# Head of a hybrid decoder step: the first weight group by row blocks, side loads from SyncE, x copied by two engines, squares added by VectorE, the 64-row tile second

### Which function is being tuned?

```python
u = x @ w_in                                     # (320,1024) @ (1024,2560)
xa, gate_b, gate_c, xl, gl = split(u)            # 5 groups of 512 columns
ya = gate_b * dwconv3(gate_c * xa)
xc = dwconv4(xl) + conv_b_b
h = RG_LRU(xc, h0, lru_wa, lru_wi, lru_lambda)   # scan over positions
yb = h * gelu(gl)
mix = concat(rms(ya), rms(yb)) @ w_out
x = layer_norm(2**0.25 * x + mix)
logits = x @ router_w + router_b                 # 32 experts, the best 4 of each row
x = layer_norm(2**0.25 * x + moe(x))             # exp_w_gate/up/down: 32 x 3 x (1024,1024) f32
```

### What does the change do?

The first column group of `w_in` comes as eight row blocks of 256 KB, each with a semaphore, and its product runs over the row blocks outside and the four column tiles inside, in four banks. The first halves of `xT` are copied by VectorE and the second ones by ScalarE. ScalarE issues the 13 parameter loads only; SyncE issues the others, between the ring's. The squares for the two RMS norms are added over the four column tiles by VectorE, so that TensorE's sum over partitions takes 3 products in place of 12. Conv half, layer norm and router go in the tile order 0, 2, 1, and the states are transposed and sent after the router's last logits.

```diff
+FIRST_BANKS = (4, 5, 6, 7)
+NORM_ORDER = (0, 2, 1)
...
@@ SyncE
                 if i == 0:
-                    first_col += 2 * P
-                    sp.dma_start(ring[:, s, :].rearrange("p (c n) -> p c n", n=CW)[:, :, 0:2 * P],
-                                 w_in_v[:, :, g * CW:first_col]).then_inc(S["first_cols"], 16)
+                    for c in range(CH):
+                        sp.dma_start(group[:, c, :], w_in_v[:, c, g * CW:(g + 1) * CW])\
+                            .then_inc(first_rows[c] if c < CH - 1 else slot_loaded[s], 16)
+                    continue
                 if i == 1:
                     sp.wait_ge(S["params_in"], 16 * 11)
...
+            sp.wait_ge(S["bd_zero"], 1)
+            for dst, name in ((wa_bd, "lru_wa"), (wi_bd, "lru_wi")):
...
+            for i in range(3):
+                for m in range(2):
+                    sp.dma_start(bias_raw[i * NE:(i + 1) * NE, m, :], biases[m]).then_inc(S["bias_in"], 16)
             for s in range(3):
                 sp.dma_start(ring[:, s, :], slot_src(s, 0)).then_inc(slot_loaded[s], 16)
+            sp.dma_start(router_w[:, :, :], a["router_w"][0].rearrange("(c p) e -> p c e", p=P))\
...
@@ ScalarE
+            for t in range(3):
+                act.wait_ge(S["xt_psum"], t + 1)
+                if t < 2:
+                    s_.copy(xT[:, 4:8, t * P:(t + 1) * P], bank[2 * t + 1][:, :].rearrange("p (c n) -> p c n", c=4))\
+                        .then_inc(S["xt_act"], 1)
...
-            s_.activation(tmp[:, :, 0:T], plain_a[:, :, 0:T], ACT.Square).then_inc(S["sqa_ok"], 1)
+            s_.activation(tmp[:, :, 0:T], plain_a[:, :, 0:T], ACT.Square).then_inc(S["squared"], 1)
...
-            for t, (t0, n) in enumerate(TILES):
-                act.wait_ge(S["var_ok"], t + 1)
+            for i, t in enumerate(NORM_ORDER):
+                n = TILES[t][1]
+                act.wait_ge(S["var_ok"], i + 1)
...
-            logit_parts(0)
-            x1t(1)
-            logit_parts(1)
-            x1t(2)
-            logit_parts(2)
+            logit_parts(NORM_ORDER[0])
+            for t in NORM_ORDER[1:]:
+                x1t(t)
+                logit_parts(t)
+            send_states()
...
@@ VectorE
-            v.tensor_tensor(sq, mixT[:, CT:CH, :], mixT[:, CT:CH, :], ALU.mult).then_inc(S["sqb_ok"], 1)
+            settle(v.tensor_tensor(sq, mixT[:, CT:CH, :], mixT[:, CT:CH, :], ALU.mult))
+            v.reduce_sum(sq_sum[:, 0, :], sq.rearrange("p c t -> p t c"), AX.X).then_inc(S["sqb_ok"], 1)
...
             gated_a(3)
+            dve.wait_ge(S["squared"], 1)
+            v.reduce_sum(sq_sum[:, 1, :], sq.rearrange("p c t -> p t c"), AX.X).then_inc(S["sqa_ok"], 1)
...
-            residual(1)
-            affine(x, 1, P, "centred_ok", 1, "rstd_ok", x1_ok[1])
-            residual(2)
-            affine(x, 2, UT, "centred_ok", 2, "rstd_ok", x1_ok[2])
+            for i, t in enumerate(NORM_ORDER[1:]):
+                residual(t)
+                affine(x, t, TILES[t][1], "centred_ok", i + 1, "rstd_ok", x1_ok[t], NORM_ORDER)
...
@@ TensorE
                 for t, (t0, n) in enumerate(TILES):
-                    for j in range(CT):
-                        last = mm(bank[7][0:n, col + t:col + t + 1], tmp[:, j, t0:t0 + n], ones[:, 0:1],
-                                  start=j == 0, stop=j == CT - 1)
+                    last = mm(bank[7][0:n, col + t:col + t + 1], sq_sum[:, col // 3, t0:t0 + n], ones[:, 0:1],
+                              start=True, stop=True)
...
+            for c in range(CH):
+                pe.wait_ge(first_rows[c] if c < CH - 1 else slot_loaded[first_slot], 16)
+                for j in range(CT):
+                    last = mm(bank[FIRST_BANKS[j]][:, 0:T], w[:, c, j * P:(j + 1) * P], xT[:, c, :],
+                              start=c == 0, stop=c == CH - 1)
+                    if c == CH - 1:
+                        last.then_inc(S["proj_done"], 1)
+                if c == 3:
+                    by_channel()
...
-            for t in range(3):
-                if t:
-                    pe.wait_ge(S["lru_left"], (None, 1, 3)[t])
+            for i, t in enumerate(NORM_ORDER):
+                if i:
+                    pe.wait_ge(S["lru_left"], 3)
                 out_product(t, CONV_BANKS[t], 0, 3).then_inc(S["out_psum"], 1)
...
+            x1t(first)
+            router(first)
+            x1t(second)
+            logit_sum(first)
+            router(second)
+            logit_sum(second)
+            states_rows()
+            x1t(third)
+            router(third)
+            logit_sum(third)
```

More of the change, by code:

```diff
@@ L128, in hybrid_layer @@
         states_out = carve(OUTS, CW)
+        sq_sum = carve(P, 2, T)
         mixT = sb("mixT", [P, CH, T])
@@ L174, in hybrid_layer @@
         S = {n: sem(n) for n in (
-            "first_cols params_in gatew_in router_in ln1_in ln2_in "
+            "params_in gatew_in router_in ln1_in ln2_in "
             "ident_ok four_ok consts_ok pads_ok bd_zero hist_ok "
-            "xt_psum xt_dve chan_psum chan_ok lam_abs lam_exp lam_w lam_ln lam_ok "
+            "xt_psum xt_dve xt_act chan_psum chan_ok lam_abs lam_exp lam_w lam_ln lam_ok "
             "proj_done xl_ok gl_ok c_ok bank_dve plain_ok xc_ok gates_psum sig_ok gelu_in gelu_t ath_ok one_m mult_ok "
-            "x_scaled h_ok sqb_ok rmsb_psum rmsb_in rmsb_ok yb_ok conv_ok gained_ok sqa_ok rmsa_psum rmsa_in rmsa_ok "
+            "x_scaled h_ok sqb_ok rmsb_psum rmsb_in rmsb_ok yb_ok conv_ok gained_ok squared sqa_ok rmsa_psum rmsa_in rmsa_ok "
             "cv_ok states_ok states_psum states_sb states_dma "
@@ L191, in hybrid_layer @@
         x_in, x1_ok, ln2_ok = ([sem(f"{n}{t}") for t in range(3)] for n in ("x_in", "x1_ok", "ln2_ok"))
+        first_rows = [sem(f"first_rows{c}") for c in range(CH)]
         half_used = [sem(f"half_used{m}") for m in range(3)]
@@ L225, in _ @@
             for i, (g, s) in enumerate(IN_GROUPS[:3]):
-                first_col = g * CW
+                group = ring[:, s, :].rearrange("p (c n) -> p c n", n=CW)
                 if i == 0:
-                    first_col += 2 * P
-                    sp.dma_start(ring[:, s, :].rearrange("p (c n) -> p c n", n=CW)[:, :, 0:2 * P],
-                                 w_in_v[:, :, g * CW:first_col]).then_inc(S["first_cols"], 16)
+                    for c in range(CH):
+                        sp.dma_start(group[:, c, :], w_in_v[:, c, g * CW:(g + 1) * CW])\
+                            .then_inc(first_rows[c] if c < CH - 1 else slot_loaded[s], 16)
+                    continue
                 if i == 1:
                     sp.wait_ge(S["params_in"], 16 * 11)
-                sp.dma_start(ring[:, s, :].rearrange("p (c n) -> p c n", n=CW)[:, :, first_col - g * CW:CW],
-                             w_in_v[:, :, first_col:(g + 1) * CW]).then_inc(slot_loaded[s], 16)
+                sp.dma_start(group, w_in_v[:, :, g * CW:(g + 1) * CW]).then_inc(slot_loaded[s], 16)
+            sp.wait_ge(S["bd_zero"], 1)
+            for dst, name in ((wa_bd, "lru_wa"), (wi_bd, "lru_wi")):
+                for odd in range(2):
+                    sp.dma_start(dst[64 * odd:64 * odd + 64, :, 64 * odd:64 * odd + 64],
+                                 a[name][0].rearrange("(j two) i o -> two i j o", two=2)[odd])\
+                        .then_inc(S["gatew_in"], 16)
+            for i in range(3):
+                for m in range(2):
+                    sp.dma_start(bias_raw[i * NE:(i + 1) * NE, m, :], biases[m]).then_inc(S["bias_in"], 16)
             for s in range(3):
                 sp.dma_start(ring[:, s, :], slot_src(s, 0)).then_inc(slot_loaded[s], 16)
+            sp.dma_start(router_w[:, :, :], a["router_w"][0].rearrange("(c p) e -> p c e", p=P))\
+                .then_inc(S["router_in"], 16)
+            sp.dma_start(router_b[:, :], a["router_b"].partition_broadcast(P).rearrange("p o n -> p (o n)"))\
+                .then_inc(S["router_in"], 16)
+            for v, name in ((ln_g, "ln1_g"), (ln_b, "ln1_b")):
+                sp.dma_start(v[:, :], a[name].partition_broadcast(P).rearrange("p o n -> p (o n)"))\
+                    .then_inc(S["ln1_in"], 16)
             for i, (g, s) in enumerate(IN_GROUPS[3:]):
@@ L375, in _ @@
             act.dma_start(params[ROW_H0:ROWS, :], a["state_lru_h"][0]).then_inc(S["params_in"], 16)
[L376 to L392, removed]
+            for t in range(3):
[3 more added lines that the diff above has]
+                        .then_inc(S["xt_act"], 1)
+                else:
+                    s_.copy(xT[:, 4:8, 2 * P:T], bank[5][:, 0:256].rearrange("p (c n) -> p c n", c=4))\
+                        .then_inc(S["xt_act"], 1)
             act.wait_ge(S["lam_abs"], 1)
@@ L400, in _ @@
                 act.wait_ge(S["proj_done"], j + 1)
-                s_.copy(xl_pad[:, j, HIST:S0], bank[j][:, 0:SEQ])
+                s_.copy(xl_pad[:, j, HIST:S0], bank[FIRST_BANKS[j]][:, 0:SEQ])
```

(135 more changed lines are left out.)

### What did one profiled run look like?

One profiled execution on the slowest core, in us unless ns is written; L12 is line 12 of the kernel. 1 busy time (PEld: TensorE's weight loads), 2 busy tenths in 40 slices (PEclk: granted clock), 3 DMA queues, 4 the chain that ended last, 5 costly groups with the idle time before them and its releaser, 6 DMA issues.

```text
span 1140.2 us, 13605 instructions
## 1 busy us (share of the span) xinstructions
PE 1083.8 (95%) x5219; PEld 434.1 (38%) x5220; DVE 373.6 (33%) x802; ACT 198.1 (17%) x322; POOL 19.0 (2%) x45
## 2 busy tenths in 40 slices
PE   7999969999999999999999999999999999999993
PEld 5776433333333333333333333333333333333330
DVE  4526385222222222222222222222222222222225
ACT  1152050111111111111111111111111111111111
POOL 1001000000000000000000000000000000000001
PEclk9999978999999999999999999999999999999997
DMA  9923237999999589999999999999999999999991
GB/s 290 408 95 139 87 116 273 427 428 429 429 428 429 248 326 427 430 427 430 428 427 431 426 430 426 429 429 426 432 426 429 429 427 430 428 429 428 428 416 46
DMA packets 39177, 423.78 MB, mean 372 GB/s; under 512 B 5835, under 2 KB 8011, under 8 KB 14590
## 3 DMA queue, kind: packets, MB, share of 16 engines
q1 hardware_dynamic: 36112, 421.15, 88.3%
q10 hardware_dynamic: 3054, 2.48, 0.8%
HBM read 422.19 MB, written 1.42 MB: 372 GB/s over the span
## 4 chain that ended last, share of the span: by engine, by line
PE 65%; DMA 30%; DVE 2%; ACT 1%; issue 1%; SPq 0%
PE bank L1141 41%; DMA ring<-in_exp_w_up 29%; PE bank L990 8%; PE bank L1177 5%; PE bank L1094 3%; PE bank L1010 3%; PE bank L1111 1%; ACT area L529 1%; PE bank L1198 1%; DMA ring<-in_w_in 1%; PE bank L1153 1%; PE bank L1165 0%; PE bank L1103 0%; PE bank L971 0%; DVE area L888 0%
## 5 line engine op out<-in xcount | busy, mean ns | idle before, releaser
L1141 PE MATMUL bank<-ring,area 128*64 128x512 f32 x3168 | 711.6, 597 | 20.0 <-DMA ring<-in_exp_w_up 11.3
L1141 PEld LDWEIGHTS bank<-ring,area 128*64 128x64 f32 x3168 | 222.9, 137 | 462.9 <-issue 422.2
L888 DVE TENSOR_TENSOR area<-bank,area 128x512 f32<-128x512 f32 (+1 forms) x204 | 128.2, 683 | 408.2 <-PE bank L1177 407.7
L1177 PE MATMUL bank<-area 64*128 64x512 f32 (+1 forms) x396 | 98.8, 615 | 0.8 <-ACT area L535 0.8
L990 PE MATMUL bank<-xT,ring 128*128 128x320 f32 x320 | 89.6, 441 | 2.8 <-DMA ring<-in_w_in 2.8
L902 DVE TENSOR_SCALAR area<-bank 128x512 f32<-128x512 f32 x33 | 22.8, 691 | 179.3 <-PE bank L1141 179.3
L525 ACT ACTIVATE area<-area 128x512 f32<-128x512 f32 x33 | 20.8, 631 | 305.3 <-DVE area L896 305.3
L990 PEld LDWEIGHTS bank<-xT,ring 128*128 128x128 f32 x320 | 61.8, 194 | 28.9 <-issue 4.4
L527 ACT COPY area<-bank 128x512 f32<-128x512 f32 x33 | 19.4, 587 | 260.0 <-PE bank L1094 260.0
L1094 PE MATMUL bank<-area,member 128*64 128x512 bf16 x528 | 62.6, 378 | 0.0
L535 ACT COPY area<-bank 128x512 f32<-128x512 f32 x33 | 19.3, 585 | 212.4 <-PE bank L1141 212.4
(11 more groups left out here) (219 smaller groups left out, 380.0 us busy)
## 6 DMA issues: line engine op xcount, KB each, us to landing
ring<-in_exp_w_gate SPq DMA_DIRECT2D x64, 2048.0 KB, 20.3
ring<-in_exp_w_up SPq DMA_DIRECT2D x64, 2048.0 KB, 20.9
ring<-in_exp_w_down SPq DMA_DIRECT2D x64, 2048.0 KB, 19.3
ring<-in_w_in SPq DMA_DIRECT2D x4, 2048.0 KB, 19.9
ring<-in_w_out SPq DMA_DIRECT2D x2, 2048.0 KB, 7.4
ring<-in_w_in SPq DMA_DIRECT2D x2, 1024.0 KB, 11.3
x<-in_x_prompt SPq DMA_DIRECT2D x2, 512.0 KB, 4.1
out_y_prompt<-area SPq DMA_DIRECT2D x2, 512.0 KB, 3.1
```

The source lines that it names most:

```text
L888: last = v.tensor_tensor(total[0:n, t, cols], src, total[0:n, t, cols], ALU.add)
L1141: last = mm(bank[b][side * UT:(side + 1) * UT, :], lhsT, w[:, c, side * HALF:(side + 1) * HALF], start=m == 2 and hf == 0 and c == 0, stop ...
L1177: last = mm(b[0:n, :] if t < 2 else b[UT * h_:UT * h_ + UT, :], spread[UT * h_:UT * h_ + UT, t0:t0 + n], y_rows[UT * h_:UT * h_ + UT, :], ...
```

### What were the times without the change?

| | |
|---|---|
| time, median of 3 runs | 1141.64 us (1140.84 to 1143.85) |
| the profiled execution | 1142.02 us |
| its span in the trace | 1140.2 us |
| TensorE busy | 1083.8 us (95%) |
| VectorE, ScalarE, GpSimd busy | 373.6, 198.1, 19.0 us |
| DMA over the span | 423.78 MB, mean 372 GB/s |
| DMA from 60 to 140 us | 105 to 111 GB/s |
| DMA in most of the expert phase | 427 to 432 GB/s |
| granted TensorE clock at 140 to 160, 160 to 180 us | 0.81, 0.76 of full speed |
| VectorE busy at 80 to 100, 100 to 120 us | 19.49, 6.25 of 20 us |
| ScalarE, copy of the states and their six issues | 135.22 to 137.85 us |
| ScalarE, copies of x into `x_parts` (line 511) | 162.51 to 165.43 us |

### What was predicted before the run?

TensorE's gapless chain was taken to bound the head until 142 us, then VectorE, ScalarE and TensorE alternately, and DMA rate the units. Gains 2.2 + 3.3 + 1.0 = 6.5 us gave 1135 us, range 1132 to 1139 us.

### Did it help?

The edit saved 0.62% of the run time.

The changed kernel takes 1135.55 us, the median of 4 executions (1133.35 to 1137.08), against 1142.66 us before, in 4 executions too (the 1141.64 us above is the median of three of them). The ratio is 0.9938, with a 95% interval from 0.9921 to 0.9955: faster by 7.1 us. The profiled execution is the fastest of the four, 1133.35 us with a span of 1131.6 us, so the two traces differ by 8.6 us and the medians by 1.5 us less.

What follows compares the result with a forecast made beforehand.

Steps and rivals of the forecast that it cites:

- The start: At the head, the first product starts at about 9.7 us in place of 11.7 us; gain 2.2 us.
- The squares: At TensorE's two sums of squares, 6 records cost 0.56 us in place of 2.23, together 3.3 us.
- The tile order and the states: Conv half to gathered rows' copy: last logits about 1.8 us earlier; after ScalarE's sends about 1 us of gain remains.
- the head's gain reaches the end nearly whole: In the unit phase, which runs at full DMA rate from the table: the head's saving, 6.5 us, arrives nearly whole.
- The forecast way to a slower kernel: Late reductions stall TensorE about 2 us per sum, sends hold ScalarE 4 us more; near 1143.5 us; slower: chance 0.04.

### Why was the prediction right, term by term?

The main cause of the gain is TensorE's chain up to the end of `w_out`'s products, which is shorter by 8.28 us in the traces. Two parts carry it. The first column group gives 4.91 us in the trace, which is of the fastest execution: with its loads and loop put back alone the kernel took 1138.65 us, 3.1 us more than the change's 1135.55 us. The sums of squares give 3.36 us: with them put back on TensorE alone it took 1138.68 us. The total was forecast as 6.5 us and measured as 7.1 us, but two of its three terms were off, in opposite directions; that the sum came out so close is in part luck.

*The start, forecast as 2.2 us.* That the first product would follow the copies of x instead of 1 MB of `w_in` was right; it starts at 8.98 us, 2.88 us earlier. Mis-sized was the rest: the forecast took the products themselves as equally long. Before, the first eight had taken 6.60 us, where eight take 4.31 us later on; TensorE had stood idle for 2.83 us ahead of them. In the kernel after, with 0.52 us of idle time, they run at the full rate from the first, worth 2.03 us more. With the new order kept and only the wait put back (2.70 us idle), sixteen products took 11.50 us in place of 8.88 us; with transposes run in that gap, they took 8.78 us though they began later. So it was TensorE's idle time, and neither the order of the loop nor the time at which they start. The gap right ahead is not all of it: in an execution with the same head, where a tile of x made TensorE wait 1.12 us between its transposes, the sixteen took 11.31 us after the same 0.52 us, and 0.65 us of the 4.91 us was left.

*The squares, forecast as 3.3 us.* Measured 3.36 us: 0.55 us in place of 2.23 us, twice. The reductions on VectorE took 2.34 and 2.35 us, forecast as 2.3 by the rate of one with 384 elements (in plain proportion its 0.80 us would have given 2.67), and ended 1.4 and 2.1 us before TensorE read them, where 1 to 3 us of slack had been estimated.

*The tile order and the states, forecast as a gain of 1 us.* This step failed: it lost 0.76 us up to ScalarE's copy of the first gathered rows. The forecast had the last logits 1.8 us earlier, by counting some 11 us from the end of tile 1's conv products; they took 12.5 us (137.11 to 149.58), and the last logits came only 0.37 us earlier against the end of tile 0's conv products. The kernel after has on its timeline, VectorE and GpSimd side by side:

```profile
131.96 2.34 POOL L366 TENSOR_TENSOR x<-x,ln_g 128x1024 f32<-128x1024 f32 x1 [38.87 <-ACT x L503]
...
133.82 1.55 DVE L770 SCALAR_TENSOR_TENSOR x<-x,mean_var,ln_g 64x1024 f32<-64x1024 f32 x1
...
134.38 3.21 POOL L367 TENSOR_TENSOR x<-x,ln_b 128x1024 f32<-128x1024 f32 x1
...
135.41 3.25 DVE L774 SCALAR_TENSOR_TENSOR x<-x,rstd,ln_b 64x1024 f32<-64x1024 f32 x1
...
138.69 1.41 DVE L739 SCALAR_TENSOR_TENSOR x<-bank,area,x 128x512 f32<-128x512 f32 x2
```

The same VectorE operation in the kernel before, with GpSimd idle:

```profile
152.51 1.28 DVE L760 SCALAR_TENSOR_TENSOR x<-x,rstd,ln_b 64x1024 f32<-64x1024 f32 x1
```

The new order puts VectorE's affine of the 64-row tile beside GpSimd's of tile 0; with order and sending put back, the two didn't meet. VectorE's second operation takes 3.25 us, where it takes 1.28 us alone, and VectorE comes to tile 1 at 138.69 us, though TensorE's products for it end at 137.11 us: 1.6 us. Next to that, tile 1's eight transposes for the router took 1.91 us, where tile 0's had taken 1.06; the granted clock was 0.79 at 142 to 150 us and 1.00 at 130 to 142 us. In the kernel before it was the 64-row tile's transposes that came last, and they took 1.11 us at a granted clock of 0.66 (150 to 158 us), against 0.71 us in the kernel after at 140.53 us. And the states, transposed ahead of them, held them back by some 0.7 us. Behind the last logits, ScalarE's sends of the states held the copy of the gathered rows until 1.1 us after TensorE had ended the gather; the forecast had foreseen this wait and sized it about right. From the end of tile 0's conv products to that copy the kernel before takes 32.31 us. With the states sent early but the new order kept, it took 32.46 us, with both put back 32.40 us, with the whole change 33.07 us, and 33.00 to 33.88 us in four other runs with its order and sending: the late sending costs 0.6 us or more and the order gives nothing. These runs show the sum; how the order's lost gain divides between GpSimd and the clock is read from the traces and was not tried apart. With order and sending both put back the kernel took 1135.83 us, within the spread of the change's own 1135.55 us.

*That the head's gain reaches the end nearly whole* was right from the first unit on. With the squares on TensorE again, the first unit's up product started 3.84 us later and the span was 3.8 us longer; with the late first product 5.93 us and 5.8 us. Between the head and that product it is not exact: with the loads and loop of the first group put back, the first gate product came 3.76 us later, the up product 5.94 us later and the span was 6.0 us longer. The 2.2 us between arose from the end of tile 0's conv products to the up product, where the granted clock was 0.74 in place of 0.83; why it was lower there wasn't tried. The forecast way to a slower kernel (reductions that make TensorE wait 2 us at each sum, sends that hold ScalarE 4 us more than the router saves; by these prices some 1144 us, where 1143.5 was written) didn't come about: neither reduction came late, and the sends held the copy of the gathered rows for 1.1 us.

### What carries over to other kernels?

Where a matrix product at the head waits for a large weight, cut the weight along the contraction and run that loop outside: the product starts with the first block. Here this also took away the idle time after which TensorE's first products ran slow, as long as x landed in time. An addition over tiles that TensorE does with many thin products can go to an engine with slack, if its result is ready before the place where TensorE reads it. Before work is reordered between engines, look which other engine's large operations it will now run beside, and what a send moved off one engine's path holds up on another.

### What did the runs show of the hardware?

*Slow first products that the clock column doesn't show.* TensorE's busy time, instructions, granted clock, DMA share and GB/s in the run with the late first product (first fence) and in the whole change (second):

```profile
12.00:15.00 3.00, 3.00 (x6) 1.00 1.05 387
```

```profile
12.00:15.00 3.00, 3.00 (x12) 1.00 1.05 388
```

In the same 3 us the one has half as many records as the other, and both show a granted clock of 1.00 and nearly the same transfers. So at the head of this kernel the durations had to be read, not that column. The Trainium skill, "TensorE: Matmul & The Clock Gate", section "Part 1: The HAM clock gate", says that the engine's clock is at half by default and that recent activity releases it. The durations agree (half the products after 2.70 us of idle time, the full rate after work in the same gap), the granted clock of 1.00 does not show it, so that the clock is what slows them is not shown here.

*VectorE and GpSimd wait for each other by whole instructions.* In the timeline above, GpSimd's operation of 131.96 us ends at 134.30 us; VectorE's, begun at 133.82 us, takes 1.55 us, which is the 0.48 us until then and 1.07 us more. GpSimd's next is 0.86 us longer than in the kernel before (3.21 against 2.35 to 2.37 us) while VectorE's still runs, and VectorE's next lasts until 1.07 us after GpSimd's end at 137.59 us. The Trainium skill, "SBUF — State Buffer", section "SBUF: two separate sides", says that a VectorE operation with two SBUF inputs and a GpSimd operation take the shared ports for a whole instruction, and the other one blocks. The trace agrees: the overlap cost GpSimd's second operation 0.86 us and VectorE's second 1.97 us (3.25 against 1.28 us).

*The first loads land unevenly.* TensorE's wait for a later tile of x was 1.12 and 1.20 us in two traces and absent in that of the whole change and in three others, with the same loads issued in the same order. Its cost was more than the wait: with 1.12 us of it, the first gate product came 4.26 us later.
